# Sample item's new row from the token tiles, expert scratch in pairs of chunks, cache copies in the conveyor

## The chip, the cores and the metric

The kernel runs on the 8 cores of one Trainium2 chip. Every core runs the same program on its own share: 2048 prompt tokens (with a halo of 128 before them) and 16 sample tokens. The metric is the device time of the slowest core in microseconds.

## The reference

One decoder layer. For every token:

```python
xn = rms_norm(h, norm_mix_w)
q, k, v, u, gv = split(xn @ w_in)              # 512, 128, 128, 512, 512 wide
q, k = rope(rms_norm(q)), rope(rms_norm(k))    # 8 query heads, 2 key heads of 64
attn = sink_attention(q, k, v, sinks, mask)    # the 128 latest positions
gm = gelu(u) * (tril(W_s) @ rms_norm(gelu(gv)) + b_s)
h = h + concat(rms_norm(attn), rms_norm(gm)) @ w_out
y = h + peer(rms_norm(h))
```

A sample token has a cache of 128 keys and values. Its attention sees cached positions 1 to 127 and its own new key and value; position 0 of the cache is masked. The outputs `new_k_sample` and `new_v_sample` are the cache moved up by one row, with the new row last.

`peer` scores 128 x 128 experts by 8 product-key heads, takes the 16 best of each head, and sums `gate * gelu(expert_u[e] . xn) * expert_v[e]`. The kernel computes all 16384 experts densely, in 128 chunks of 128, and multiplies by a weight that is zero for experts that were not chosen.

## The kernel before

**The item loop.** Items i = 0 to 17 are the halo, 16 tiles of 128 prompt tokens, and the sample tile (16 rows) at i = 3 (SPOS). Each engine runs `rest(i)` (attention, gate, output projection, the router's scores of item i-1) in step with `front(i+1)` (norm, input projection, rotary). PE, ACT and DVE pass the item to each other by semaphores. SP's program is one ordered list: for each i it loads an item ahead (L334, L335), waits for `h` of item i, stores y (L435), then the transposed tokens XTs (L340) and the scores Ss (L342) of item i-1. ACT may write the scores buffer Sst of the next item only when the store of the last has landed (semaphore S_st). DVE also does the routing of the first four tiles in the gaps of the loop (`fill`), from scores that SP reads back into four buffers Sb (L348).

**The sample item.** SP loads the cache of all 16 sequences to KSj and VSj (L397, L398; row j on partition j). Row 0, which is masked, is to be replaced by the new key and value: SP waits for `qks` of item 3, stores the 16 new rows to the last row of nk_s and nv_s (L400, L401), waits for these stores, and loads them to partition 0 of KSj and VSj (L404, L405). DVE waits for that (`kv_ld`) before it casts both to bf16 (L1101, L1102); PE transposes the keys (L639), multiplies with the queries (L646), ACT takes the exponential (L874), PE multiplies with the values (L653). The other 127 rows of the outputs are copied from the inputs at i = 6 (L393, L394), HBM to HBM, 1016 KB each.

**The casts.** POOL issues 64 casting transfers from HBM to HBM: the f32 expert matrices become bf16 in the scratch UTs and Vs (L507, L508). There are four per item from i = 1 on, each reading 2 MB and writing 1 MB, contiguous. POOL waits for `xn` of the item, at i = 2 also for the cache load (`kv_all`). They share the core's 16 DMA engines with SP's transfers.

**The conveyor.** 768 steps, one per chunk and pass; step n works on chunk n % 128 for up to three tiles at once, and a tile enters every 128/3 steps. Window w is the 42 or 43 steps between two entries: window 0 has one tile and the sample rows (144 columns), window 1 two (256), windows 2 to 15 three (384), window 16 two with the sample rows (272), window 17 one with them (144). A step is `mm1(n)` (L737: eight matmuls of a chunk of UTb with the columns of XTr), ACT's gelu (L964), DVE's weights (L1342, L1345), and two steps later `mm2` (L752, L763: Vb, two matmuls per tile). In window w DVE also builds one-hot matrices of tile w+1 (L1181 to L1185) and routes tile w+3; PE and ACT make the weights WT from them (L693, L903).

Each step needs one chunk of UTb and one of Vb, 256 KB each. Rings of five buffers take them; SP issues `load_u(n)` and `load_v(n)` in each step: the first waits for `act_ps` of step n-5, the second for `mm2` of step n-5. SP's queue is in order, so a wait of one holds all behind it. Scores of tile w+4 are loaded at steps 22, 24, 26, 28 of window w.

Of the kernel before, what the change touches and what calls it, by code (L numbers as in the profile page):

```python
# [18 lines left out]
NS = 16  # L19
# [7 lines left out]
NR, LAG = 5, 2  # L27
# [21 lines left out]
def each(i):  # L49
    return upto(i, 1, 1, 1)  # L50
# [57 lines left out]

class Sems:
# [35 lines left out]
def build_nc():  # L145
# [34 lines left out]
    UT_d = din("UT", [NCH, 128, 1024])  # L180
    V_d = din("Vv", [NCH, 128, 1024])
# [9 lines left out]
    UTs = nc.dram_tensor("UTs", [NCH, 128, 1024], BF16, kind="Internal").ap()  # L191
    Vs = nc.dram_tensor("Vs", [NCH, 128, 1024], BF16, kind="Internal").ap()
# [3 lines left out]
    with contextlib.ExitStack() as top:  # L196
        def pst(name, shape, dt):
# [52 lines left out]
        t, o = place(nc, o, [("UTb0", [128, 1024], BF16), ("Vb0", [128, 1024], BF16), ("XTr", [128, 8, 768], BF16), ("UTb1", [128, 1024], BF16)])  # L250
        T.update(t)
        assert o <= o_late, (o, o_late)
        t, o = place(nc, o_late, [("UTb3", [128, 1024], BF16), ("Vb3", [128, 1024], BF16), ("UTb4", [128, 1024], BF16)])
        T.update(t)
        assert o <= o_small
        t, o = place(nc, o_small, [(f"{x}b{i}", [128, 8, 128], BF16) for x in "AB" for i in range(2)] + [
# [20 lines left out]
        KSj, VSj, KSb, KTs, VSa, PTs, OsT = (T[k] for k in ("KSj", "VSj", "KSb", "KTs", "VSa", "PTs", "OsT"))  # L277
        WT, WS, XTr, hb = (T[k] for k in ("WT", "WS", "XTr", "hb"))
        UTb, Vb, HT = [T[f"UTb{i}"] for i in range(NR)], [T[f"Vb{i}"] for i in range(NR)], [T[f"HT{i}"] for i in range(3)]
# [20 lines left out]
        s = Sems(nc, top, [f"{x}_cast{q}" for x in ("UTs", "Vs") for q in range(4)] + [f"{x}_ld{i}" for x in ("U", "V") for i in range(NR)] + [f"S_ld{i}" for i in range(4)] + [f"XT_ld{i}" for i in range(4)] + [  # L300
            "consts0", "consts", "early", "win0", "win1", "win2", "win3", "wout", "in_ld0", "in_ld1", "in_ld2", "in_ld3", "y_st0", "y_st1",
            "wq0", "wq1", "wq2", "wq3", "skT", "wc_ps", "wc_outA", "wc_outD", "R_ps", "R_out", "S_st", "XT_st",
            "nkp_st", "ks_st", "ks_st2", "kv_all", "kv_ld", "ngv_st",
# [17 lines left out]
        def sync_program(sp):  # L321
# [22 lines left out]
            def load_scores(p, u):  # L344
                m = ORDER[p]
                if p >= 1:
                    sp.wait_ge(s["S_used"], 4 * (p - 1) + u + 1)
                sp.dma_start(out=Sb[u][0:sub_rows(m), :], in_=Ss[128 * m:128 * m + sub_rows(m), u * 512:(u + 1) * 512]).then_inc(s[f"S_ld{u}"], 16)  # L348
# [9 lines left out]
            def load_u(n):  # L358
                if n < NCH:
                    sp.wait_ge(s[f"UTs_cast{n // 32}"], 128)  # L360
                if n >= NR:
                    sp.wait_ge(s["act_ps"], n - NR + 1)
                sp.dma_start(out=UTb[n % NR][:, :], in_=UTs[n % NCH]).then_inc(s[f"U_ld{n % NR}"], 16)

            def load_v(n):
                if n < NCH:
                    sp.wait_ge(s[f"Vs_cast{n // 32}"], 128)
                if n >= NR:
                    sp.wait_ge(s["mm2"], n - NR + 1)
                sp.dma_start(out=Vb[n % NR][:, :], in_=Vs[n % NCH]).then_inc(s[f"V_ld{n % NR}"], 16)  # L370
# [18 lines left out]
            for i in range(1, NT + 2):  # L389
                if i >= 2 and i + NX - 2 <= NT + 1:  # L390
                    load_item(i + NX - 2)
                if i == 6:
                    sp.dma_start(out=nk_s[:, 0:127, :], in_=ck[:, 1:128, :]).then_inc(s["ks_st"], 16)  # L393
                    sp.dma_start(out=nv_s[:, 0:127, :], in_=cv[:, 1:128, :]).then_inc(s["ks_st"], 16)  # L394
                if i == SPOS - 1:
                    sp.wait_ge(s["wc_ps"], 32)
                    sp.dma_start(out=KSj[:, :, :], in_=ck.rearrange("b j c -> j b c")).then_inc(s["kv_all"], 16)  # L397
                    sp.dma_start(out=VSj[:, :, :], in_=cv.rearrange("b j c -> j b c")).then_inc(s["kv_all"], 16)  # L398
                    sp.wait_ge(s["qks"], each(SPOS))
                    sp.dma_start(out=nk_s[:, 127, :], in_=kf[0:NS, :]).then_inc(s["ks_st2"], 16)  # L400
                    sp.dma_start(out=nv_s[:, 127, :], in_=vf[0:NS, :]).then_inc(s["ks_st2"], 16)  # L401
                    sp.wait_ge(s["ks_st2"], 32)
                    sp.wait_ge(s["kv_all"], 32)
                    sp.dma_start(out=KSj[0:1, :, :], in_=nk_s[:, 127:128, :].rearrange("b j c -> j b c")).then_inc(s["kv_ld"], 16)  # L404
                    sp.dma_start(out=VSj[0:1, :, :], in_=nv_s[:, 127:128, :].rearrange("b j c -> j b c")).then_inc(s["kv_ld"], 16)  # L405
                if i == SPOS:
                    sp.wait_ge(s["gvn"], body_items(i))
                    sp.dma_start(out=ngv_s, in_=gvn_f[0:NS, :]).then_inc(s["ngv_st"], 16)
                if i == 5:
                    sp.wait_ge(s["av_ps"], 2 * body_items(SPOS))  # L410
# [8 lines left out]
                if i == NT + 1:  # L419
# [7 lines left out]
                    sp.dma_start(out=XTr[:, :, 496:512], in_=XTs[SMP, :, :, 0:NS]).then_inc(s["XS_ld"], 16)  # L427
                    load_u(1)
                    load_v(1)
                    load_u(2)  # L430
# [1047 lines left out]
```

## Time and profile before

| | us |
|---|---|
| runs shown: median of 3 | 3215.65 |
| lowest, highest | 3059.41, 3432.5 |
| profiled execution | 3057.12 |
| its span, slowest core (core 1) | 3055.6 |
| spans of the cores | 3018.3 to 3055.6 |
| busy: PE, DVE, ACT, POOL | 2499.2, 1645.0, 923.9, 395.6 |

The span reaches from the first to the last instruction of a core. A busy share is an average over stages with different limits, so the profile is read stage by stage: the views of a stretch tell which engine or queue is at work all the time, and the waits tell who ended whose idle time. "SPq" is SP issuing transfers; the landing time of a transfer runs from its issue to its completion.

### The profile page before, as it was taken

Reading aid. Unit: us, or ns where it says so; the run is one execution under the profiler, and the core shown is the slowest. Engines: PE = TensorE matmul, PEld = TensorE weight load, DVE = VectorE, ACT = ScalarE, POOL = GpSimd, SP = SyncE. Lnnn points to the kernel's source line nnn. Section 1 sums busy time; section 2 is a strip of 40 time slices with the busy share of each in tenths; the row PEclk is TensorE's granted clock in tenths of the full one; section 3 lists DMA queues with packets and bytes.
Section 4 is the critical chain, followed back from the end, with each engine's and each line's share of the span. In section 5 each row is a group of like instructions: output and inputs, shape, how many; then the busy total and the mean of one; then the engine's idle time right before and its main releaser. Section 6 shows DMA issues by size and latency. Waiting matters only on the chain.

```text
span 3055.6 us, 51947 instructions; the slowest of 8 cores (3018.3 to 3055.6 us)
## 1 busy us (share of the span) xinstructions
PE 2499.2 (82%) x15144; PEld 1349.3 (44%) x15144; DVE 1645.0 (54%) x4908; ACT 923.9 (30%) x1905; POOL 395.6 (13%) x103
## 2 busy tenths in 40 slices
PE   3626463464546789999999999999999999999998
PEld 1312221222222456555555555555555555555543
DVE  3423563656565777755756656667557554331111
ACT  2413332333333433323323323233223333231111
POOL 1000020303020022202112022022022020000000
PEclk7657676676767799999999999999999999999999
DMA  9899888788862588766766667677667666666778
GB/s 176 124 131 125 147 116 114 139 128 146 126 120 68 169 262 269 210 207 210 215 205 215 207 202 222 205 208 220 198 213 218 207 197 198 207 202 208 223 227 266
DMA packets 288844, 569.40 MB, mean 186 GB/s; under 512 B 60672, under 2 KB 65984, under 8 KB 283920
## 3 DMA queue, kind: packets, MB, share of 16 engines
q1 hardware_dynamic: 279472, 488.49, 52.4%
q0 software_dynamic: 9104, 77.60, 20.9%
q8 instruction: 137, 2.24, 0.3%
q14 instruction: 131, 1.07, 0.1%
HBM read 605.27 MB, written 107.48 MB: 233 GB/s over the span
## 4 chain that ended last, share of the span: by engine, by line
PE 74%; DVE 8%; DMA 6%; issue 5%; ACT 5%; another core or an unknown queue 1%; SPq 1%; DVEq 0%; ACTq 0%; POOL 0%; POOLq 0%
PE p_T L737 28%; PE p_O L763 10%; PE p_M L763 9%; PE p_T L763 4%; PE p_F L763 4%; PE p_F L531 4%; PE p_F L693 4%; PE p_M L680 3%; DMA s_UTb<-UTs 3%; PE p_M L595 2%; PE p_T L595 2%; DMA s_win_b<-win 1%; PE p_T L525 1%; ACT L837 1%
## 5 line engine op out<-in xcount | busy, mean ns | idle before, releaser
L737 PE MATMUL p_T<-s_XTr,s_UTb 128*128 128x384 bf16 (+3 forms) x6144 | 1023.5, 310 | 24.4 <-DMA s_UTb<-UTs 21.2
L964 ACT ACTIVATE s_HT<-p_T 128x384 bf16<-128x384 f32 (+3 forms) x768 | 351.5, 458 | 1425.1 <-PE p_T L737 1425.1
L737 PEld LDWEIGHTS p_T<-s_XTr,s_UTb 128*128 128x128 bf16 x6144 | 581.3, 98 | 455.3 <-issue 51.3
L1345 DVE TENSOR_TENSOR s_HT<-s_HT,s_WT 128x128 bf16<-128x128 bf16 (+2 forms) x1024 | 274.0, 288 | 709.3 <-ACT s_HT L964 708.9
L491 POOL TENSOR_TENSOR s_Ge<-s_iotaf,s_Gd 128x128 f32<-128x128 f32 (+1 forms) x17 | 353.2, 20779 | 1411.9 <-DVE s_Gd L1260 1411.9
L763 PE MATMUL p_O<-s_Vb,s_HT 128*128 128x512 bf16 x1536 | 459.4, 381 | 3.0 <-DVE s_hb L1310 3.0
L763 PE MATMUL p_M<-s_Vb,s_HT 128*128 128x512 bf16 x1280 | 416.9, 379 | 2.5 <-DVE s_hb L1310 2.5
L903 ACT CAST s_WT<-p_F 128x512 bf16<-128x512 f32 x512 | 295.5, 580 | 12.0 <-PE p_F L693 11.7
L763 PE MATMUL p_F<-s_Vb,s_HT 128*128 128x512 bf16 x640 | 242.5, 379 | 2.5 <-DVE s_hb L1310 2.5
L763 PE MATMUL p_T<-s_Vb,s_HT 128*128 128x512 bf16 x640 | 242.6, 379 | 0.0
L525 PE MATMUL p_T<-s_identb,s_xn_b 128*128 128x128 bf16 (+1 forms) x280 | 33.7, 296 | 225.0 <-DVE s_xn_b L986 114.4
L693 PE MATMUL p_F<-s_Ab,s_Bb 128*128 128x128 bf16 x2064 | 202.8, 224 | 17.2 <-ACT s_WT L903 11.5
L763 PEld LDWEIGHTS p_O<-s_Vb,s_HT 128*128 128x128 bf16 x1536 | 134.8, 98 | 150.0 <-issue 43.1
L693 PEld LDWEIGHTS p_F<-s_Ab,s_Bb 128*128 128x128 bf16 x2064 | 159.4, 100 | 76.2 <-issue 21.1
L531 PE MATMUL p_F<-s_win_b,s_xnT 128*128 128x512 bf16 (+3 forms) x552 | 150.7, 445 | 40.2 <-DVE s_xnT L989 34.5
L763 PEld LDWEIGHTS p_M<-s_Vb,s_HT 128*128 128x128 bf16 x1280 | 125.1, 98 | 130.1 <-issue 22.9
L1181 DVE TENSOR_TENSOR s_Ab<-s_iotab,s_slotP 128x1024 bf16<-128x1024 bf16 x256 | 175.1, 684 | 11.5 <-ACT s_slotP L912 5.8
L1185 DVE TENSOR_TENSOR s_Ab<-s_Ab,s_slotP 128x1024 bf16<-128x1024 bf16 x256 | 175.0, 683 | 0.1
L1182 DVE TENSOR_TENSOR s_Bb<-s_iotab,s_slotP 128x1024 bf16<-128x1024 bf16 x256 | 175.0, 684 | 0.0
L680 PE MATMUL p_M<-s_wout_b,s_catT 128*128 128x512 bf16 (+1 forms) x272 | 94.4, 524 | 91.9 <-DVE s_catT L1140 91.9
L525 PEld LDWEIGHTS p_T<-s_identb,s_xn_b 128*128 128x128 bf16 (+1 forms) x280 | 25.8, 134 | 239.8 <-issue 239.8
L1342 DVE TENSOR_TENSOR s_HT<-s_HT,s_WS 128x16 bf16<-128x16 bf16 x128 | 21.0, 164 | 183.0 <-ACT s_HT L964 182.9
(173 smaller groups left out, 2120.4 us busy)
## 6 DMA issues: line engine op xcount, KB each, us to landing
s_UTb<-UTs SPq DMA_DIRECT2D x768, 256.0 KB, 3.9
s_Vb<-Vs SPq DMA_DIRECT2D x768, 256.0 KB, 3.6
UTs<-UT POOLq DMA_DIRECT2D x32, 1024.0 KB, 29.0
Vs<-Vv POOLq DMA_DIRECT2D x32, 1024.0 KB, 35.8
Ss<-s_Sst SPq DMA_DIRECT2D x16, 1024.0 KB, 5.6
s_Sb<-Ss SPq DMA_DIRECT2D x64, 256.0 KB, 4.6
s_xt<-xp SPq DMA_DIRECT2D x17, 512.0 KB, 6.2
y_p<-s_ht SPq DMA_DIRECT2D x16, 512.0 KB, 6.8
```

Source lines behind the costliest of these rows:

```text
L491: pool.tensor_tensor(out=Ge[0:n, :], in0=etile[0:n, :], in1=Gd[0:n, :], op=ALU.pow).then_inc(s["Ge"], 1)
L531: m = pe.matmul(bank[0:Pn, 0:nw], lhsT=xnT[:, dc, 0:Pn], rhs=win_b[:, dc, n0:n0 + nw], start=(dc == 0), stop=(dc == 7))
L680: m = pe.matmul((M0, M1)[half][0:Pn, :], lhsT=catT[:, dc, 0:Pn], rhs=wout_b[:, dc, half * 512:(half + 1) * 512], start=(dc == 0), stop=(dc ...
L693: mm = pe.matmul(bank[:, t * 128:(t + 1) * 128], lhsT=Bb[b][:, tq + t, :], rhs=Ab[b][:, tq + t, :], start=True, stop=True)
L737: mm = pe.matmul(A[:, c0:c1], lhsT=UTb[n % NR][:, dc * 128:(dc + 1) * 128], rhs=XTr[:, dc, base + c0:base + c1], start=(dc == 0), stop=(dc ...
L763: mm = pe.matmul(Acc[m % 3][half][:, :], lhsT=HT[n % 3][:, c0:c1], rhs=Vb[n % NR][:, half * 512:(half + 1) * 512], start=(n == first_step( ...
L903: act.copy(out=dst, in_=bank[:, :].rearrange("p (t i) -> p i t", t=4)).then_inc(s["W_out"], 1)
L964: act.activation(out=HT[n % 3][:, c0:c1], in_=A[:, c0:c1], func=AF.Gelu).then_inc(s["gelu"], 1)
L1181: v.tensor_tensor(out=av, in0=io, in1=i1, op=ALU.is_equal).then_inc(s["aeq"], 1)
L1182: v.tensor_tensor(out=bv, in0=io, in1=i2, op=ALU.is_equal)
L1185: v.tensor_tensor(out=av, in0=av, in1=gg, op=ALU.mult).then_inc(s["onehot"], 1)
L1345: last = v.tensor_tensor(out=hv, in0=hv, in1=WT[:, s0:s1, n % NCH, :], op=ALU.mult)
```

## The change

1. The sample item no longer puts the new row into KSj and VSj. DVE copies the new key and value to `knew` and `vnew`; SP stores these to nk_s and nv_s with no one waiting behind. DVE computes q x k of the new row for each head (`pv`, `pnew`), ACT takes its exponential, DVE multiplies it with the new value and adds both to the denominator and the numerator of the attention. The masked cached row's weight is set to zero (memset of row 0 of PTs), which PE now waits for.
2. The copies of the 127 cached rows move from item 6 to step 17 of windows 5 and 7.
3. The scratch holds pairs of chunks: 128 rows of 2048 elements at a pitch of 2112 (ROW). UTb and Vb become rings of three pairs (NRP); SP loads a pair of U in even and of V in odd steps, 512 KB each.
4. To make room, later tiles are routed from two score buffers and not four (`score_buffer`), loaded at steps 22, 24 of window w-4 and 9, 13 of window w-3. UTb1 lies on two score buffers, so SP waits for `S_used` 16 before it is first loaded.

```diff
-NR, LAG = 5, 2
+NRP, LAG = 3, 2
+ROW = 2048 + 64
...
-    UTs = nc.dram_tensor("UTs", [NCH, 128, 1024], BF16, kind="Internal").ap()
+    UTs = nc.dram_tensor("UTs", [NCH // 2, 128, ROW], BF16, kind="Internal").ap()
...
             def load_scores(p, u):
-                m = ORDER[p]
+                m, b = ORDER[p], score_buffer(p, u)
                 if p >= 1:
-                    sp.wait_ge(s["S_used"], 4 * (p - 1) + u + 1)
+                    sp.wait_ge(s["S_used"], before_in_buffer(p, u))
...
+            def load_u(q):
+                if q < NCH // 2:
+                    sp.wait_ge(s[f"UTs_cast{q // 16}"], 128)
+                if q >= NRP:
+                    sp.wait_ge(s["act_ps"], 2 * (q - NRP) + 2)
+                sp.dma_start(out=UTb[q % NRP][:, :, :].rearrange("p c x -> p (c x)"), in_=UTs[q % (NCH // 2), :, 0:2048]).then_inc(s[f"U_ld{q % NRP}"], 16)
...
+                if q >= NRP:
+                    sp.wait_ge(s["mm2"], 2 * (q - NRP) + 2)
...
-                if i == 6:
-                    sp.dma_start(out=nk_s[:, 0:127, :], in_=ck[:, 1:128, :]).then_inc(s["ks_st"], 16)
-                    sp.dma_start(out=nv_s[:, 0:127, :], in_=cv[:, 1:128, :]).then_inc(s["ks_st"], 16)
...
-                    sp.wait_ge(s["qks"], each(SPOS))
-                    sp.dma_start(out=nk_s[:, 127, :], in_=kf[0:NS, :]).then_inc(s["ks_st2"], 16)
-                    sp.dma_start(out=nv_s[:, 127, :], in_=vf[0:NS, :]).then_inc(s["ks_st2"], 16)
-                    sp.wait_ge(s["ks_st2"], 32)
-                    sp.wait_ge(s["kv_all"], 32)
-                    sp.dma_start(out=KSj[0:1, :, :], in_=nk_s[:, 127:128, :].rearrange("b j c -> j b c")).then_inc(s["kv_ld"], 16)
-                    sp.dma_start(out=VSj[0:1, :, :], in_=nv_s[:, 127:128, :].rearrange("b j c -> j b c")).then_inc(s["kv_ld"], 16)
                 if i == SPOS:
+                    sp.wait_ge(s["kvnew"], 1)
+                    sp.dma_start(out=nk_s[:, 127, :], in_=knew[0:NS, :]).then_inc(s["ks_st"], 16)
+                    sp.dma_start(out=nv_s[:, 127, :], in_=vnew[0:NS, :]).then_inc(s["ks_st"], 16)
...
-                if n >= NR:
-                    load_u(n)
-                    load_v(n)
+                if n >= 2 * NRP and n % 2 == 0:
+                    load_u(n // 2)
+                if n >= 2 * NRP and n % 2 == 1:
+                    load_v(n // 2)
...
-                if k in (0, 2, 4, 6) and w == 0:
+                if k in (0, 2) and w == 0:
                     load_scores(POS[3], k // 2)
-                if k in (22, 24, 26, 28) and w + 4 < NSUB:
+                if k in (9, 13) and w + 3 < NSUB:
+                    load_scores(POS[w + 3], k // 4)
+                if k in (22, 24) and w + 4 < NSUB:
                     load_scores(POS[w + 4], (k - 22) // 2)
...
+                if k == 17 and w == 5:
+                    sp.dma_start(out=nk_s[:, 0:127, :], in_=ck[:, 1:128, :]).then_inc(s["ks_st"], 16)
+                if k == 17 and w == 7:
+                    sp.dma_start(out=nv_s[:, 0:127, :], in_=cv[:, 1:128, :]).then_inc(s["ks_st"], 16)
...
-                    pool.dma_start(out=UTs[k * 4:(k + 1) * 4], in_=UT_d[k * 4:(k + 1) * 4]).then_inc(s[f"UTs_cast{k // 8}"], 16)
+                    pool.dma_start(out=UTs[k * 2:(k + 1) * 2, :, 0:2048].rearrange("c p x -> p c x"), in_=UT_d[k * 2:(k + 1) * 2].rearrange("c p x -> p c x")).then_inc(s[f"UTs_cast{k // 8}"], 16)
...
+                    act.wait_ge(s["pn"], 2)
+                    act.activation(out=pnew[0:NS, :], in_=pnew[0:NS, :], func=AF.Exp, scale=0.125).then_inc(s["pn_ex"], 1)
...
                 if kind == SAMPLE:
-                    v.wait_ge(s["kv_ld"], 32)
+                    v.wait_ge(s["kv_all"], 32)
...
+                    v.wait_ge(s["pn"], 1)
+                    v.tensor_reduce(out=pnew[0:Pn, :], in_=pv[0:Pn, :].rearrange("p (h d) -> p h d", d=64), axis=AX.X, op=ALU.add).then_inc(s["pn"], 1)
...
+                    v.memset(PTs[0:1, :], 0.0).then_inc(s["pt0"], 1)
```

## Rows read from the trace of the kernel before

**Rows 1.** The page, part 2: busy tenths in 40 slices.
```profile
PE   3626463464546789999999999999999999999998
DMA  9899888788862588766766667677667666666778
```

**Rows 2.** The view of the cores: span and mean clock.
```profile
core 1: 3055.6 us, clock 0.891
core 3: 3018.5 us, clock 0.896
```

**Rows 3.** Timeline of PE: the first L737 of core 1 and of core 3.
```profile
1027.48 0.66 PE L737 MATMUL p_T<-s_XTr,s_UTb 128*128 128x144 bf16 x8
...
990.54 0.66 PE L737 MATMUL p_T<-s_XTr,s_UTb 128*128 128x144 bf16 x8
```

**Rows 4.** Windows view, core 1: conveyor windows 0, 2 to 15, and 17.
```profile
core 1: us, PE busy (x) PEld busy (x) DVE busy (x) ACT busy (x) POOL busy (x), PEclk, DMA share, GB/s
1027.50:1123.40 95.90, 80.44 (x640) 42.55 (x639) 68.95 (x262) 30.98 (x80) 20.77 (x1) 0.91 0.82 251
...
1210.60:2864.10 1653.50, 1645.45 (x10055) 911.16 (x10055) 946.58 (x2912) 501.06 (x1049) 228.47 (x11) 1.00 0.69 209
...
2969.00:3050.40 81.40, 71.44 (x518) 32.12 (x515) 13.98 (x86) 12.22 (x42) 0.00 (x0) 1.00 0.84 275
```

**Rows 5.** PE by line in windows 0 and 17: busy, mean ns | idle before, releaser.
```profile
L737 PE MATMUL p_T<-s_XTr,s_UTb 128*128 128x144 bf16 x344 | 30.6, 235 | 10.3 <-DMA s_UTb<-UTs 7.8 <-ACT s_HT L964 2.5
...
L737 PE MATMUL p_T<-s_XTr,s_UTb 128*128 128x144 bf16 x336 | 27.8, 225 | 10.0 <-DMA s_UTb<-UTs 9.7 <-issue 0.2
```

**Rows 6.** The chain that ended last, item loop: start us, us, what.
```profile
168.33 19.77 DMA nv_s<-s_vf
188.90 17.69 DMA s_VSj<-nv_s
...
301.04 8.97 SPq L340
...
491.38 23.38 another core or an unknown queue
```

**Rows 7.** Waits over the run: us in total, times, longest.
```profile
POOL UTs L507 <- DMA s_VSj<-cv: 122.1, 1, 122.1
...
DVE s_VSa L1101 <- DMA s_VSj<-nv_s: 35.4, 1, 35.4
...
ACT s_Sst L859 <- DMA Ss<-s_Sst: 23.5, 1, 23.5
```

**Rows 8.** Timeline of SP around 462 us.
```profile
462.25 0.48 SPq L342 DMA_DIRECT2D Ss<-s_Sst  x1
```

**Rows 9.** DMA view of 440 to 478 us: queues, and issues with landing times.
```profile
q0 software_dynamic: 175, 4.16, 98.7%
q1 hardware_dynamic: 51, 0.21, 1.4%
...
Ss<-s_Sst SPq DMA_DIRECT2D x1, 1024.0 KB, 52.5
```

**Rows 10.** Timeline of POOL at the start, and around the sample item.
```profile
13.53 0.56 POOL L508 DMA_DIRECT2D Vs<-Vv  x1
...
167.64 0.21 DVE L1036 CAST s_ks<-s_kf 16x128 bf16<-16x128 f32 x1
...
170.12 1.23 DVE L1163 TENSOR_TENSOR s_XTo<-p_T,s_nwffn 128x1024 bf16<-128x1024 bf16 x1 [1.26 <-PE p_T L525]
...
206.72 1.25 DVE L1101 CAST s_VSa<-s_VSj 128x2048 bf16<-128x2048 f32 x1 [35.38 <-DMA s_VSj<-nv_s]
...
209.01 0.67 DVE L1053 TENSOR_TENSOR s_gvt<-s_gvg 16x512 f32<-16x512 f32 x1
...
216.17 0.34 ACT L874 ACTIVATE s_PTs<-p_M 128x64 bf16<-128x64 f32 x2
```

**Rows 11.** Windows view of 450 to 460 us, when casts alone run.
```profile
450.00:460.00 10.00, 5.71 (x16) 2.05 (x16) 7.06 (x18) 0.00 (x0) 0.00 (x0) 0.66 0.97 107
```

**Rows 12.** DMA issues over the run: KB each, median us to landing.
```profile
s_UTb<-UTs SPq DMA_DIRECT2D x768, 256.0 KB, 3.9
...
s_Sb<-Ss SPq DMA_DIRECT2D x64, 256.0 KB, 4.6
...
nk_s<-ck SPq DMA_DIRECT2D x1, 1016.0 KB, 14.8
nv_s<-cv SPq DMA_DIRECT2D x1, 1016.0 KB, 22.9
```

More of the change, by code:

```diff
@@ L106, with score_buffer, score_loads, before_in_buffer @@
 FILL = dict([(i, 1 + i % 2) for i in range(5, NT + 1)] + [(NT + 1, 2)])
+def score_buffer(p, u):
+    return u if p < 4 else u % 2
+def score_loads(p, u):
+    return p + 1 if p < 4 else 4 + 2 * (p - 4) + u // 2 + 1
+def before_in_buffer(p, u):
+    if p < 4:
+        return 4 * (p - 1) + u + 1
+    if u >= 2:
+        return 4 * p + u - 1
+    return 4 * (p - 1) + (u + 1 if p == 4 else u + 3)
 class Sems:
@@ L437, in sync_program @@
                     sp.wait_ge(s["nkp_st"], 32)
+                    load_v(1)
+                    load_u(2)
                     load_v(2)
-                    for n in (3, 4):
-                        load_u(n)
-                        load_v(n)
                     sp.dma_start(out=hb[0:NS, :], in_=y_s).then_inc(s["hb_ld"], 16)
@@ L736, in mm1 @@
                 for dc in range(8):
-                    mm = pe.matmul(A[:, c0:c1], lhsT=UTb[n % NR][:, dc * 128:(dc + 1) * 128], rhs=XTr[:, dc, base + c0:base + c1], start=(dc == 0), stop=(dc == 7))
+                    mm = pe.matmul(A[:, c0:c1], lhsT=UTb[q % NRP][:, n % 2, dc * 128:(dc + 1) * 128], rhs=XTr[:, dc, base + c0:base + c1], start=(dc == 0), stop=(dc == 7))
                 mm.then_inc(s["act_ps"], 1)
@@ L751, in mm2 @@
                     for half in range(2):
-                        mm = pe.matmul(Acc[lane][half][0:NS, :], lhsT=HT[n % 3][:, c0:c1], rhs=Vb[n % NR][:, half * 512:(half + 1) * 512],
+                        mm = pe.matmul(Acc[lane][half][0:NS, :], lhsT=HT[n % 3][:, c0:c1], rhs=Vb[q % NRP][:, n % 2, half * 512:(half + 1) * 512],
                                        start=(n in (0, first_step(NSUB))), stop=(n in (first_step(1) - 1, LAST_STEP - 1)))
@@ L762, in mm2 @@
                     for half in range(2):
-                        mm = pe.matmul(Acc[m % 3][half][:, :], lhsT=HT[n % 3][:, c0:c1], rhs=Vb[n % NR][:, half * 512:(half + 1) * 512],
+                        mm = pe.matmul(Acc[m % 3][half][:, :], lhsT=HT[n % 3][:, c0:c1], rhs=Vb[q % NRP][:, n % 2, half * 512:(half + 1) * 512],
                                        start=(n == first_step(m)), stop=(n == first_step(m) + NCH - 1))
@@ L1036, in front @@
                 v.tensor_copy(out=ks[0:Pn, :], in_=kf[0:Pn, :]).then_inc(s["qks"], 1)
+                if kind == SAMPLE:
+                    v.tensor_copy(out=knew[0:Pn, :], in_=kf[0:Pn, :])
+                    v.tensor_copy(out=vnew[0:Pn, :], in_=vf[0:Pn, :]).then_inc(s["kvnew"], 1)
                 if kind != SAMPLE:
@@ L1113, in rest @@
                 fill(FILL.get(i, 0))
+                if kind == SAMPLE:
+                    v.wait_ge(s["kvnew"], 1)
+                    v.wait_ge(s["pn_ex"], 1)
+                    v.tensor_tensor(out=pv[0:Pn, :].rearrange("p (s j d) -> p s j d", s=2, j=4), in0=vnew[0:Pn, :].rearrange("p (s d) -> p s d", s=2).unsqueeze(2).to_broadcast([Pn, 2, 4, 64]),
+                                    in1=pnew[0:Pn, :].rearrange("p (s j) -> p s j", s=2).unsqueeze(3).to_broadcast([Pn, 2, 4, 64]), op=ALU.mult).then_inc(s["pn"], 1)
                 for kv in range(2):
@@ L1120, in rest @@
                     v.wait_ge(s["md"], n_md)
+                    if kind == SAMPLE:
+                        v.tensor_tensor(out=dk, in0=dk, in1=pnew[0:Pn, kv * 4:(kv + 1) * 4], op=ALU.add).then_inc(s["md"], 1)
+                        n_md += 1
+                        v.wait_ge(s["md"], n_md)
                     v.reciprocal(out=dk, in_=dk).then_inc(s["md"], 1)
```

91 lines of the change are left out of this document (47 added, 44 removed).

## The prediction

> **What bounds the kernel now.** The page's slices come first [rows 1]: PE climbs from slice 14 on and is at nine tenths from slice 16, so the run has two halves, the item loop and the conveyor. The spans of the cores come next [rows 2]: the time is that of the slowest core, and core 1 is 37.1 us behind core 3. The first matmul of L737 starts at 1027.48 us on core 1 and at 990.54 on core 3 [rows 3]: 36.9 of the 37.1 us arise ahead of the conveyor, which takes the same 2028 us on both.
>
> The conveyor's stages [rows 4]: in windows 2 to 15 PE is busy 1645.45 of 1653.50 us with the DMA engines at 0.69. Nothing that feeds PE can help there. In window 0 PE is busy 80.44 of 95.90 us and in window 17 71.44 of 81.40, with DMA shares of 0.82 and 0.84. These two stages have few columns per step and still load 512 KB for each, so a late UTb shows: PE waits 7.8 us for it in window 0 and 9.7 in window 17 [rows 5].
>
> In the item loop I read the chain of waits for its long pieces [rows 6]. Two stand out. At 168.33 us the new value row goes to HBM (19.77 us) and comes back at 188.90 (17.69 us); the waits say that DVE lost 35.4 us to it in front of L1101. At 491.38 the chain shows 23.38 us without a name; the waits name it: ACT waited 23.5 us for the store of the scores [rows 7]. That store was issued at 462.25 us [rows 8] and landed in 52.5 us. What held it is in the DMA view of 440 to 478 us [rows 9]: the casts' queue has 98.7% of the engines with 175 packets, that is 38 x 16 x 0.987 / 175 = 3.4 us a packet and 24 KB written in each, while the other queue gets through 51 small ones. A transfer of SP that meets a burst of casts goes ahead one packet at a time between packets of microseconds. The same explains why 8 KB took 19.77 us at 168.
>
> **Part 1, the sample item.** Removed: two row stores, the wait for them, and two row loads in front of DVE's L1101. With them gone DVE can go on when s_XTo of item 2 is done: L1163 starts at 170.12 and takes 1.23 us, L1101 started at 206.72 [rows 10]. The wait is 35.4 us, and PE, ACT and the next item's front stand behind it. What could be late next is the load of the whole cache, kv_all. POOL waited 122.1 us for it [rows 7] after its first casts, whose last issue began at 13.53 us [rows 10]: it landed near 136, 35 us before it is wanted.
>
> Added on the path: two copies of 128 columns (0.21 each, as L1036), the product q x k and its sum over 64 (0.67 each, as L1053, both 512 columns on 16 rows) with 0.17 us between them, and one exponential on ACT (0.34 or less, as L874): 0.42 + 1.34 + 0.17 + 0.34 = 2.3 us [rows 10]. The memset of row 0 and the product with v lie beside PE's transposes of item 4 and the wait for the attention's matmuls. The two extra adds per side (about 0.8 us a side from the same rows) come while ACT still waits for PE's key and query banks; without that cover they would cost 1.6 us. Net: 35.4 - 2.3 = 33.1 us gained, bounds 28 and 35.
>
> **Part 2, the casts.** The scratch has rows of 4096 B at a pitch of 4224, so a cast of 1 MB can no longer be written in pieces of tens of KB: an engine gets 16 pieces of 4 KB. At 107 GB/s for all engines [rows 11], 6.7 each, a piece takes 0.61 us where it took 3.4 on average. SP's transfers then wait 0.6 us and not 3 to 5 between two packets of their own. The store of 462 us has 24 packets per engine ahead of its end (8 rows each of y, XTs and Ss). A small packet takes 38 x 16 x 0.014 / 51 = 0.17 us [rows 9]. At 0.61 + 0.17 us that is 19 us and not 52.5; it would land at 481, and ACT wants it at 491. So I take the whole 23.5 us as gained on the slowest core, bounds 0 and 23.5. The casts themselves move the same bytes. A burst of 4 MB takes 39 us at that rate, and an item about 54 (1027 us less the two stalls, for 18 items): only casts slower by 38% would pace the loop, and I cost them at nothing.
>
> Core 1 lost another 36.9 - 23.5 = 13.4 us against core 3 in the loop, and both lose to issues such as L340's 8.97 us at 301 [rows 6], when SP's queue was full behind a burst. These shrink with the packets too. Between 0 and 13.4 I take 8, since they are many small waits of one kind.
>
> The copies of the caches at item 6 leave the loop. No wait stands there, so nothing is gained.
>
> **Part 3, the conveyor.** 384 pairs of loads of 512 KB replace 768 of 256 KB. Before, U(n+1) is issued behind V(n), which waits for mm2 of step n-5: three steps ahead of its use. After, U(q+1) is issued behind V(q), at mm2 of step 2q-5, which runs in step 2q-3; U(q+1) is wanted in step 2q+2. That is four steps. In window 17 a step has 71.44 / 42 = 1.70 us of PE work. The DMA moved 275 GB/s at a share of 0.84, so 327 at full share, and 512 KB need 1.60 us [rows 4]. PE would just be the bound there, if the loads come evenly. They come in bursts of 1 MB: 3.2 us for the bytes and about 3 us of fixed part (3.9 us landing of 256 KB less 0.8 [rows 12]) are 6.2 us against a lead of 6.8. Nearly all of the 9.7 us of waits goes; I take 8, bounds 0 and 9.7. In window 0 the waits are 7.8 us. But there the four scores loads now come at steps 0, 2, 9 and 13 instead of 0, 2, 4 and 6, since two buffers serve four, and the last two have three steps of 1.9 us to land where 256 KB take 4.6 [rows 12] behind a V pair. I take 4, bounds -6 and 7.8.
>
> In windows 2 to 15 a step lasts 1653.5 / 597.3 = 2.77 us, the lead is 11.1 us and the pair lands in 6.2. The cover is 4.9 us. The two cache copies now stand in the same queue in windows 5 and 7; they landed in 14.8 and 22.9 us under the casts [rows 12], and 1 MB at the loads' rate is 3.2 us. If they hold the queue for 6 us, the pair behind comes about 1 us late, twice: 2 us, bounds 0 and 2 x (22.9 - 4.9) = 36, the near end because no casts run then.
>
> The order ahead of the conveyor (V1, U2 and V2 only behind the last y) asks for 1.5 MB, 5 us, some 35 us ahead of step 2. Hidden.
>
> **Sum.** -33.1 - 23.5 - 8 - 4 - 8 + 2 = -74.6 us. The profiled execution ran 3057.1 us, 1.5 more than its span of 3055.6. That gives 2982.5, I say 2982. The three times shown before are 3059.41, 3215.65 and 3432.5; the profiled execution agrees with the lowest, and the forecast is for that kind of execution, 7% under the median of 3215.65. All percentages are against 3057. About 2% is what a measurement of this kernel can tell from no change.
>
> **Rivals.**
>
> *The packets stay big.* If an engine takes all pieces of a cast's share in one turn, the score store waits as before, and parts of the 8 us stay too: 2982 + 23.5 = 3006, up to 3014. For it: I see the piece size only, not how turns are given. Against: the loads with 2 KB pieces share the engines without such waits. The Trainium skill, page "DMA: Bandwidth & Descriptors", section "Queues, rings and completion order", says that an engine changes queues only at packet bounds and that a packet typically holds 9 to 17 descriptors. With the 16 pieces of a cast in one packet the time would be this rival's 3006; with each piece a packet, it would be mine. Chance 0.17.
>
> *The pairs bring nothing at the two ends.* Bursts of 1 MB miss the 6.8 us, and the scores come late in window 0. Then the 12 us are not gained and up to 6 lost: 2994 to 3000. For it: 6.2 against 6.8 is close. Chance 0.13.
>
> *The pairs are late throughout (slower).* Place: windows 2 to 15, 299 pairs, PE at L737. From a landing of 11.1 us on, each further microsecond of a pair costs 299 us; the gains of 74.6 are eaten at 0.25 us, and 0.5 us gives 2982 + 150 = 3132. The DVE's wait for the third and fourth scores would have the same price per window only. Against: landing would have to be nearly twice 6.2 us, at a DMA share of 0.69. Chance 0.10.
>
> *The sample's gain is given back.* Bursts of casts come 33 us earlier and pile up on those of items 2 and 3; a score store of item 1 to 4 becomes late like that of 491 us, some 15 to 23 us: 2998 to 3005. This needs big packets or slower casts. Chance 0.07.
>
> **Chances.** My forecast 0.53, with its own range 2955 to 2996. Its low side is core 1 coming down to core 3 in full with both ends gaining all: 3020 - 33.1 - 17.5 + 2 = 2971, and some for the loop. The range 2950 to 3035 holds all cases but the slower rival, and leaves a tenth for what no case foresees. Faster by over 2% means under 2996: 0.53 and half of the second rival, 0.60. Slower by over 2%, over 3118: 0.10. Within: 0.30.
>
> **What would show it.** The wait of L1101 is gone and core 1 reaches L737 about 64 us earlier, near 963. Ss lands in about 19 us under casts, and ACT has no wait for it. The casts' queue has 16 data packets per engine and cast. Window 17 lasts 73 us. PE stays over 99% in windows 2 to 15. I am wrong if a wait for Ss stays over 10 us, if the casts need over 51 us an item, or if L737 waits for UTb in windows 2 to 15.

## The result and the profile after

| | before | after |
|---|---|---|
| median of the runs beside each other, us | 3137.53 (4 runs) | 3016.11 (4 runs) |
| lowest, us | 3056.98 | 3012.42 |
| profiled execution, us | 3057.12 | 3012.42 |
| spans of the cores, us | 3018.3 to 3055.6 | 2998.6 to 3010.6 |

The ratio of after to before is 0.9873, with a 95% interval of 0.9841 to 0.9906. The change makes the kernel about 1.3% faster, 44.7 us between the two profiled executions. The forecast was 74.6. (The medians hold executions in which one die ran at a lower clock; the ratio leaves them out.)

The ledger comes first. POOL issues the casts of item i when the norm of item i is done, so the start of each burst is a clock of the loop. The timeline of POOL on the slowest core of before (core 1), first burst lines of items 4, 5, 6, 9 and 10, each with the wait ahead of it:

```profile
223.13 0.49 POOL L507 DMA_DIRECT2D UTs<-UT  x1 [82.29 <-DVE s_xn_b L986]
269.22 0.49 POOL L507 DMA_DIRECT2D UTs<-UT  x1 [44.15 <-DVE s_xn_b L986]
324.75 0.49 POOL L507 DMA_DIRECT2D UTs<-UT  x1 [53.59 <-DVE s_xn_b L986]
...
479.48 0.49 POOL L507 DMA_DIRECT2D UTs<-UT  x1 [36.87 <-DVE s_xn_b L986]
554.56 0.49 POOL L507 DMA_DIRECT2D UTs<-UT  x1 [73.14 <-DVE s_xn_b L986]
```

The same view and bursts of after, on its slowest core (core 0):

```profile
187.92 0.68 POOL L527 DMA_DIRECT2D UTs<-UT  x1 [45.29 <-DVE s_xn_b L1010]
...
233.88 0.68 POOL L527 DMA_DIRECT2D UTs<-UT  x1 [43.26 <-DVE s_xn_b L1010]
...
320.20 0.68 POOL L527 DMA_DIRECT2D UTs<-UT  x1 [83.63 <-DVE s_xn_b L1010]
...
474.90 0.68 POOL L527 DMA_DIRECT2D UTs<-UT  x1 [36.16 <-DVE s_xn_b L1010]
...
525.36 0.68 POOL L527 DMA_DIRECT2D UTs<-UT  x1 [47.77 <-DVE s_xn_b L1010]
```

Read it as differences. Item 4 is 35.2 us ahead. Item 6 is only 4.6 us ahead: between items 5 and 6 nearly all of the sample's gain is lost again. Item 9 is still 4.6 ahead. At item 10 the lead is 29.2: the stall of 491 us [rows 7] is gone. The first L758 follows at 995.47 us (timeline of PE, core 0), against 1027.48 [rows 3]: 32.0. The spans differ by 45.0, so the conveyor brought 13.0. (This sets the slowest core of before against the slowest of after. As means over the eight cores item 6 is 6.0 us ahead, the start of the conveyor 18.9, and the conveyor is 11.3 us shorter.)

**The sample item** does what it was to do. The timeline of DVE, after, core 0: the two products of the new row, then the cast that used to wait 35.4 us:

```profile
168.87 1.23 DVE L1212 TENSOR_TENSOR s_XTo<-p_T,s_nwffn 128x1024 bf16<-128x1024 bf16 x1 [1.27 <-PE p_T L545]
170.01 0.67 DVE L1126 TENSOR_TENSOR s_pv<-s_qs,s_ks 16x512 f32<-16x512 bf16 x1
170.78 0.67 DVE L1129 TENSOR_REDUCE s_pnew<-s_pv 16x8 f32<-16x512 f32 x1
171.43 1.24 DVE L1131 CAST s_VSa<-s_VSj 128x2048 bf16<-128x2048 f32 x1
```

**What took the gain.** The chain that ended last, after, has this at the scores of the sample item (start us, us, what), and the waits of DVE the line below it (us in total, times, longest):

```profile
266.52 44.45 DMA Ss<-s_Sst
311.07 3.55 DMA s_Sb<-Ss
```
```profile
DVE s_Sb L1248 <- DMA s_Sb<-Ss: 45.7, 2, 40.5
```

The store is that of the sample's own scores (16 rows, 128 KB). DVE's first routing fill, placed in item 5, needs scores that SP reads back (Sb) behind it. The store takes 44 us, and DVE stands 40.5 us. Before had the same wait at 9.4 us (waits of DVE, core 1):

```profile
DVE s_Sb L1199 <- DMA s_Sb<-Ss: 15.7, 2, 9.4
```

The DMA view of after, 262 to 312 us, says why (queues: packets, MB, share of the 16 engines; then issues with KB and landing):

```profile
q0 software_dynamic: 1321, 5.07, 89.2%
q1 hardware_dynamic: 1776, 1.35, 10.1%
...
s_Sb<-Ss SPq DMA_DIRECT2D x3, 256.0 KB, 3.8
...
Ss<-s_Sst SPq DMA_DIRECT2D x1, 128.0 KB, 44.4
...
XTs<-s_XTo SPq DMA_DIRECT2D x1, 32.0 KB, 45.0
```

The casts have 89% of the engines. Eight were issued at 136 to 142 us, four at 188, four at 234. The DMA view of 136 to 320 us holds these 16 alone (after, then before):

```profile
q0 software_dynamic: 4352, 16.78, 81.8%
```
```profile
q0 software_dynamic: 768, 16.78, 82.1%
```

81.8% of 184 us are 151 us of all 16 engines, 9.4 for each cast. SP's queue takes another 11.3% of 136 to 300 us, 19 us. From 136 on that is work up to about 305. In the windows view PE is idle from 280 to 310, and in 290 to 300 the DMA share is 1.00:

```profile
290.00:300.00 10.00, 0.00 (x0) 0.00 (x0) 0.00 (x0) 0.00 (x0) 0.00 (x0) 0.50 1.00 106
```

**The stall of 491 us** is gone as forecast. The DMA view of after, 436 to 474 us, against [rows 9]; the store of the scores lands in 24.2 us and not 52.5:

```profile
q0 software_dynamic: 952, 3.70, 83.0%
...
Ss<-s_Sst SPq DMA_DIRECT2D x1, 1024.0 KB, 24.2
```

**The conveyor** in the windows view of after, core 0, windows 0, 2 to 15 and 17, against [rows 4], and its wait for UTb over the run:

```profile
995.50:1084.40 88.90, 74.73 (x629) 41.01 (x639) 68.62 (x262) 30.75 (x80) 20.77 (x1) 0.96 0.82 260
1169.30:2823.20 1653.90, 1635.67 (x9869) 911.28 (x10055) 946.77 (x2912) 501.18 (x1049) 228.48 (x11) 1.00 0.67 210
2927.20:3005.10 77.90, 68.78 (x508) 32.76 (x515) 13.98 (x86) 12.20 (x42) 0.00 (x0) 1.00 0.86 281
```
```profile
PE p_T L758 <- DMA s_UTb<-UTs: 12.3, 13, 2.3
```

PE by line in windows 0 and 17 of after, against [rows 5]:

```profile
L758 PE MATMUL p_T<-s_XTr,s_UTb 128*128 128x144 bf16 x344 | 29.0, 228 | 6.3 <-DMA s_UTb<-UTs 3.8 <-ACT s_HT L988 2.5
...
L758 PE MATMUL p_T<-s_XTr,s_UTb 128*128 128x144 bf16 x336 | 27.8, 226 | 7.7 <-DMA s_UTb<-UTs 7.3 <-issue 0.2
```

Window 0 is 7.0 us shorter, window 1 2.3, window 16 0.9, window 17 3.5, windows 2 to 15 the same. In window 0 the waits for UTb give 4.0 of the 7.0 us. The mean granted clock of the stretch is 0.96 against 0.91 (1.00 is 2.4 GHz), and the matmuls are shorter for it, L758's 228 ns against 235. The eight cores have 0.92 to 0.94 in the first 89 us of the conveyor before and 0.94 to 0.96 after.

### The profile page after: what moved, and what is told of

The parts are those of the page before. It is cut to its first block, busy times and chain, and to the rows that moved or that the text cites. A ratio compares the mean times of both kernels' runs of the same rounds, so it can differ in the third digit from the quotient of the medians.

```text
span 3010.6 us, 50044 instructions; the slowest of 8 cores (2998.6 to 3010.6 us)
## 1 busy us (share of the span) xinstructions
PE 2466.7 (82%) x14881; PEld 1347.0 (45%) x15144; DVE 1647.7 (55%) x4918; ACT 923.9 (31%) x1906; POOL 407.7 (14%) x103
## 3 DMA queue, kind: packets, MB, share of 16 engines
q0 software_dynamic: 23440, 77.60, 21.6%
## 4 chain that ended last, share of the span: by engine, by line
PE 75%; DVE 9%; issue 6%; ACT 5%; DMA 5%; DVEq 0%; SPq 0%; ACTq 0%; POOL 0%; POOLq 0%
PE p_T L758 28%; PE p_O L785 10%; PE p_M L785 9%; PE p_T L785 5%; PE p_F L785 4%; PE p_F L713 4%; PE p_F L551 4%; PE p_M L700 3%; PE p_M L615 2%; PE p_T L615 2%; DMA s_UTb<-UTs 2%; DMA Ss<-s_Sst 2%; DMA s_win_b<-win 1%; PE p_T L545 1%; PE p_M L774 1%
## 5 line engine op out<-in xcount | busy, mean ns | idle before, releaser
L758 PE MATMUL p_T<-s_XTr,s_UTb 128*128 128x384 bf16 (+3 forms) x6144 | 1022.0, 309 | 15.6 <-DMA s_UTb<-UTs 12.3
L758 PEld LDWEIGHTS p_T<-s_XTr,s_UTb 128*128 128x128 bf16 x6144 | 581.4, 98 | 441.5 <-issue 30.7
L785 PE MATMUL p_O<-s_Vb,s_HT 128*128 128x512 bf16 x1446 | 438.9, 380 | 9.8 <-issue 3.0
L785 PE MATMUL p_M<-s_Vb,s_HT 128*128 128x512 bf16 x1214 | 392.1, 379 | 6.4 <-DVE s_hb L1359 2.7
L785 PE MATMUL p_F<-s_Vb,s_HT 128*128 128x512 bf16 x570 | 216.0, 379 | 2.5 <-DVE s_hb L1359 2.5
L551 PE MATMUL p_F<-s_win_b,s_xnT 128*128 128x512 bf16 (+3 forms) x522 | 144.3, 436 | 45.7 <-DVE s_xnT L1013 34.5
L551 PEld LDWEIGHTS p_F<-s_win_b,s_xnT 128*128 128x128 bf16 (+1 forms) x552 | 64.3, 119 | 114.7 <-issue 73.9
```

Source lines behind the costliest of these rows:

```text
L551: m = pe.matmul(bank[0:Pn, 0:nw], lhsT=xnT[:, dc, 0:Pn], rhs=win_b[:, dc, n0:n0 + nw], start=(dc == 0), stop=(dc == 7))
L758: mm = pe.matmul(A[:, c0:c1], lhsT=UTb[q % NRP][:, n % 2, dc * 128:(dc + 1) * 128], rhs=XTr[:, dc, base + c0:base + c1], start=(dc == 0), ...
L785: mm = pe.matmul(Acc[m % 3][half][:, :], lhsT=HT[n % 3][:, c0:c1], rhs=Vb[q % NRP][:, n % 2, half * 512:(half + 1) * 512], start=(n == fir ...
```

## The experiments

Theory: a pile of casts. The loop's first 300 us are bounded by the casts' work on the 16 engines; whatever is saved ahead of that is waited for at the next transfer that someone needs. Rivals: the sample's 1024 pieces of 32 B hold its own scores; the packets' size; the fill's place. Ratios are to the kernel before on the same chip, with their 95% intervals. Kernels of different runs were timed on different chips, so I use places in the loop and the waits as much as the totals.

**The sample's tokens in full rows, and big pieces.** Both leave nothing out; the first writes unused columns besides.

```diff
-sp.dma_start(out=XTs[m, :, :, 0:Pn], in_=XTo[i % 2][:, :, 0:Pn])
+sp.dma_start(out=XTs[m], in_=XTo[i % 2][:, :, :])
```

> The changed kernel, but the store of the sample item's tokens writes all 128 columns (rows of 2 KB, 8 pieces an engine) and not 16 (32 B, 64 pieces an engine). Theory A (the casts' queue and SP's queue take turns piece by piece, about 0.65 us a turn while casts run, so the number of pieces in SP's queue sets the landing): of some 113 pieces an engine ahead of the first score load of item 5, 56 are gone; that load comes 10 to 20 us sooner, the wait of DVE at 274 us falls from 40.5 us to 20 to 30, and the run is 10 to 20 us shorter. Theory B (a transfer of SP just lands when the pile of casts has ended, whatever its pieces): wait and time unchanged.

Ratio 0.9843 (0.9822 to 0.9864), median 3018.08. The store landed in 20.4 us instead of 44.4, but the loads behind it took 26.4 instead of 3.8, and DVE still waited 38.9 us. The small pieces delayed the store, not DVE: what comes next in the chain meets the same full engines. Of the two theories in the expectation neither had both: the store came sooner, as A has it, and wait and time stayed, as B has it.

The second adds to it ROW = 2048 and contiguous casts:

```diff
-pool.dma_start(out=UTs[k*2:(k+1)*2, :, 0:2048].rearrange("c p x -> p c x"), ...)
+pool.dma_start(out=UTs[k*2:(k+1)*2], in_=UT_d[k*2:(k+1)*2])
```

> As the kernel before it in this job, with one more edit: the scratch is not padded and each cast writes 1 MB contiguously, as in the kernel before. If small cast pieces are what let SP's transfers through (my prediction), the 1 MB score store of about 457 us needs some 50 us again and not 24, ACT waits for it 13 to 24 us on some cores, and the wait of DVE at 274 us is back at about 40: 20 to 40 us more than with small pieces. If the piece size of the casts does not matter, both kernels are equal.

1.0014 (0.9994 to 1.0035), median 3076.01: the whole gain is gone. The chain of core 0:

```profile
202.54 57.75 another core or an unknown queue
...
517.86 31.35 another core or an unknown queue
```

The waits of ACT name both as the store of the scores (89.4 us in two waits). The first was issued at 167.48 us and landed in 92.8 (28.2 in after). The wait of some 40 us that was expected in front of the fill did not come (7.4 on this core); ACT's wait took its place. So without the small pieces the rest of the change brings nothing.

**Part 1 alone, and the pairs alone.**

> The kernel before with the sample item's part alone (new row from the token tiles, masked row; copies stay at item 6, single chunks, contiguous casts). If the gain of 34 us is given back at item 5 by the pile of casts, DVE waits about 40 us for the scores there, and the time is within 10 us of the kernel before. If it was the small pieces of the casts that cost the gain, this kernel keeps it and is 30 us or more faster than before. The unnamed stall near 490 us, 13 to 23 us on some cores, should still be there unless the stall at 274 us moves the bursts apart.

1.0084 (1.0053 to 1.0115): slower. Waits of ACT, core 0:

```profile
ACT s_Sst L858 <- DMA Ss<-s_Sst: 58.5, 2, 58.1
```

The store near 165 us stands behind the pile in big pieces, and 58 us are lost where 35 were saved. The expectation had the loss, but at another wait (40 us of DVE in front of the fill, which shows 7.2) and with no cost over before.

> The kernel before with the scratch in padded pairs (small cast pieces, rings of three pairs, two score buffers) and its old sample item; the cache copies stay at item 6. The wait for the two round trips at 168 us stays, but 8 KB should land in under 10 us and not 19.77, so it falls from 35.4 to some 15 to 20 us; the score store of 462 us lands in about 24 us and ACT does not wait for it; the conveyor is 13 us shorter. With no pile moved forward there is no 40 us wait for scores at item 5. Sum against before: 15 to 20 + 13 to 23 on the slow cores + 13: 45 us or more, a time near 3010, as fast as the whole change. If the gain of the whole change came from the sample item, this kernel is only 13 us faster.

0.9812 (0.9624 to 1.0), lowest 3022.76. The interval holds the whole change and no change at all, so the places in the loop must tell: the conveyor starts at 987 to 999 us over the eight cores, at 986 to 995 in after, at 991 to 1027 before. The pairs with the small pieces thus bring nearly all of the change. Waits of DVE, slowest core:

```profile
DVE s_Sb L1221 <- DMA s_Sb<-Ss: 29.1, 2, 23.7
DVE s_VSa L1123 <- DMA s_VSj<-nv_s: 17.1, 1, 17.1
```

Here 17.1 us at the old sample item and 23.7 in front of the fill make 40.8; in after it is nothing and 40.5. Item 6 starts at 318 to 323 us here (cores 0, 1, 3 and 6), at 313 to 320 in after, at 318 to 325 before. With the pile there, part 1 is worth 4.0 us at item 6 (means of the eight cores, 319.2 and 315.2); for the rest it only chooses where the pile is waited for. The expectation had no such wait in front of the fill.

**The pad.** After with ROW = 2048 and the same loop order (partition first).

> The changed kernel without the padding of 64 elements: rows of 4096 B at a pitch of 4096, all else the same. If the pieces of 4 KB come from the order of the loops of the cast (partition first, then chunk) and not from the pad, the casts' queue has the same 272 packets a cast, the landing times are the same, and the time is within 5 us. If the pad is what cuts the pieces, packets fall to 48 a cast and the stores wait as before: 30 us or more slower. The pitch of 4224 makes every other row start off a bound of 256 B: without it the last window could be 1 to 2 us shorter.

0.9831 (0.9698 to 0.9964), still 23440 packets in the casts' queue, still 40.9 us in front of the fill. The loop order of the transfer alone cuts a cast into pieces; the pad is not needed for it. Whether the pad alone would do it too was not run. PE's waits for UTb add up to 17.2 us here and to 12.3 in after, so no gain from the other pitch shows.

**Moving the fill.** The first routing fill goes from item 5 to item 6, once in after and once with full rows.

```diff
-FILL = dict([(i, 1 + i % 2) for i in range(5, NT + 1)] + ...)
+FILL = dict([(i, 2 if i in (6,7,9,11,13,15) else 1) for i in range(6, NT + 1)] + ...)
```

> The changed kernel, but DVE takes the first pieces of routing at item 6 and not 5 (the same number in all, 136 steps, a few more per item later). The scores of tile 0 still come at 311 us; DVE wants them only near 318. If the 40 us at 274 us are a wait for data that nothing else in the item needs, they are gone and the run is 30 to 38 us shorter, near 2980. If DMA itself holds up the items (their inputs or stores), another wait takes the place of this one and the time stays within 10 us.

0.9873 (0.9684 to 1.0062). A miss: the wait did not go. ACT now waits up to 26.2 us for a store of the scores, then DVE 52.9 for the loads. The pile accounts for it, though no run isolates this: the casts of item 6 are issued at 282.59 us and not at 320.20 (core 0), while the older ones still run; 20 x 9.4 = 188 us of casts from 136 on, with SP's transfers between, last beyond 324. In the windows view the DMA share is 0.98 until 350 us; the store of the sample's scores lands in 53.3 us and the loads behind it in 33.6.

> Both edits: routing from item 6 and the sample item's tokens stored in rows of 2 KB. The scores of tile 0 then land near 290 to 315, with more room to 318. Equal to the kernel before it in this job within 5 us if that one has no wait left there; better by up to 10 if some cores still wait.

0.9757 (0.9658 to 0.9856), median 3005.88, with 22.5 us left in front of the fill.

**Moving the casts** is the direct test. First, item 3 issues none and items 10 and 14 issue six:

```diff
-for k in (2 * i - 2, 2 * i - 1):
+first, done = done, done + {SPOS: 0, 10: 3, 14: 3}.get(i, 2)
+for k in range(first, done):
```

> The changed kernel, but item 3 issues no casts: all later ones move back by one item, and items 10 and 14 issue six instead of four. If the wait of 40.5 us at 274 us comes from the pile of casts of items 2 to 5 (16 MB from 136 us on, 9.9 us each), it is gone or under 8 us, and the run is some 33 us shorter, near 2982. If it comes from the many small pieces alone, it stays above 20 us. The risk is a new wait at items 10 and 14: under 10 us.

0.9824 (0.9772 to 0.9876). The store at 268 us lands in 11.9 us and the loop is 31 us ahead at item 6 (core 0), but behind the burst of six the loads of scores take 46 us (near 527), and DVE waits 20.3. Six at 9.4 us are 56 us of work in an item of 51. The wait went where the theory said it would, and a new pile took part of the gain. So the next kernel keeps four everywhere:

```diff
+g = i if i < SPOS else i - 1
-for k in (2 * i - 2, 2 * i - 1):
+for k in (2 * g - 2, 2 * g - 1) if i != SPOS else ():
...
+# k = 30, 31 behind power(3)
```

> The changed kernel, in which item 3 issues no casts, each later burst of four is issued one item later, and the last four go out behind the last item. Theory (pile of casts): the 40.5 us wait of DVE for the scores of item 5 exists because the casts issued by 136, 140 and 188 us keep the 16 DMA engines full until about 300; with four casts of 9.9 us fewer the store and the loads that follow it land in under 20 us and the wait is under 5 us. The earlier run with late casts gave that, but new waits of 20 to 41 us behind its two bursts of six; here no burst has more than four, so these must be missing too, the slowest core starts the conveyor near 960 and the time is near 2980. Rival (the wait moves): whatever order the casts have, the loop needs the same transfers in the same time; a wait of 20 us or more for Ss or Sb comes up at another item, and the time is 3000 to 3015. The last four casts end some 40 us behind the start of the conveyor's window 0, where their load on the DMA could cost PE up to 10 us.

0.9773 (0.9756 to 0.979), median 2991.35, clearly below the change alone (0.9841 to 0.9906, on another chip). DMA view, 255 to 300 us, core 0, then the waits of DVE:

```profile
Ss<-s_Sst SPq DMA_DIRECT2D x1, 128.0 KB, 12.9
```
```profile
DVE s_Sb L1253 <- DMA s_Sb<-Ss: 15.0, 3, 8.9
```

Item 6 starts at 285 to 289 us (the same four cores), and the first L763 at 963.73 on the slowest core, 31.7 us earlier than in after. The wait that was to be under 5 us is 8.9, and the lowest time is 2987.32, where near 2980 was expected. The span falls by only 24.0, as the conveyor takes 7.7 us more: the wait for UTb is 18.2 instead of 12.3 us, and the rest is not explained.

> The same with the sample's tokens stored in rows of 128 columns. Theory (pile of casts): 0 to 10 us below the run without it, since the 1024 pieces of 32 B then no longer stand ahead of the scores at 266 us: 2970 to 2980. Rival (the wait moves): equal to the kernel with full rows alone, 3003 to 3018.

> Full rows for the sample's tokens, the last four casts behind the last item, and the routing fills from item 6 instead of 5, all three together. Theory (pile of casts): the wait that the fills put onto the scores of item 5 is already gone with the casts of item 3 moved, so the fills bring nothing more: within 6 us of the run without them. Rival (the wait moves): each of the three brings its own part, and this one is below 2970.

0.9764 (0.9745 to 0.9784) and 0.9758 (0.9742 to 0.9774). Neither the full rows nor the later fills bring more once the pile is gone. (For the full rows 2970 to 2980 us was expected; the lowest is 2987.29.) The first of the three is the version to keep: 2.3% under before.

**No casts at all in items 2 to 9** (eight per item from 10 on, twelve in the last).

> The changed kernel, in which items 2 to 9 issue no casts and items 10 on issue eight each (the last twelve). It measures the item loop without casts from the end of the first burst (about 50 us) to item 9. Theory (pile of casts): without them items 4 to 9 take their own pace of about 51.5 us each and no wait for Ss or Sb is over 5 us; the norm of item 9, at which POOL issues its burst at 525 us in the changed kernel, is done near 484. Rival (the loop is bound by its own transfers or engines there): it stays within 10 us of 525. From item 10 on the casts pile up, eight at 9.9 us in each item of 51, so the whole run is longer than 3012, by up to 200 us, and its end is not compared.

Timeline of POOL, core 0, the burst of item 10:

```profile
485.83 0.74 POOL L529 DMA_DIRECT2D UTs<-UT  x1 [89.36 <-DVE s_xn_b L1012]
```

That is 39.5 us ahead of after (525.36; the expectation's "item 9" is this burst). With the casts of item 3 moved it is 493.62, so all casts that are left cost the loop 8 us up to there. The longest wait for scores before that burst is 1.3 us. The second half shows the price of a pile: 1.0412 in all, and a store of the scores that ACT waits 170.8 us for.

**Was the 35.4 us the trip's?** The same order of casts with the old sample item, with the pairs and in the kernel before:

> The pairs and the small pieces with the old sample item (the new row by way of HBM, the cached rows copied at item 6), and item 3 without casts, each later burst one item later, the last four behind the last item. With the run that has the same casts and the new sample item it gives the worth of part 1 when no pile stands at item 5. In the kernel with the casts of item 3, part 1 was worth 10 us: item 6 was reached at 318 to 323 us without it and at 313 to 320 with it. Theory (pile of casts; the wait of L1101 costs the old sample item some 17 us under small pieces, less the 2.3 us that part 1 adds): item 6 is reached near 302 and not at 285 to 289, and the time is 12 to 17 us over 2991, thus 3003 to 3008. Rival (part 1 is worth its 33 us, as forecast): item 6 near 320, 3020 to 3024. Second rival (part 1 is worth nothing here either, the loop makes it up): 2985 to 2995.

0.9767 (0.9732 to 0.9802), as good as with the new sample item within the interval. Item 6 starts at 293 to 298 us (the same four cores), where 302 was expected and part 1 has 285 to 289: part 1 is worth some 8 us in the loop. The three times of 2995.65 to 3006.2 us lie between the theory's 3003 to 3008 and the second rival's 2985 to 2995. Waits of DVE, slowest core:

```profile
DVE s_VSa L1128 <- DMA s_VSj<-nv_s: 7.3, 1, 7.3
```

> The kernel before, with only the order of the casts changed: item 3 issues none, each later burst one item later, the last four behind the last item. The casts stay contiguous, in pieces of tens of KB. Theory (pile of casts): the 35.4 us in front of L1101 are mostly the pile too, so this wait falls to under 20 us with no change to the sample item, and item 6 is reached some 20 us before the 323 us of before, near 303. The big pieces remain, so the stall at 491 (a store of scores under a burst) may stay on some cores: 3015 to 3040 in all, against 3004 for the same order with small pieces. Rival (the trip over HBM is the cost): the wait stays at 30 us or more, item 6 within 6 us of 323, and the time within 10 us of before.

Lowest 3014.14 us, where the kernel before had 3040.10 beside it, and no interval. Waits of DVE and ACT, slowest core (core 7), and its chain:

```profile
DVE s_VSa L1106 <- DMA s_VSj<-nv_s: 6.0, 1, 6.0
...
ACT s_Sst L864 <- DMA Ss<-s_Sst: 22.2, 1, 22.2
```
```profile
166.46 6.17 DMA nv_s<-s_vf
173.44 1.92 DMA s_VSj<-nv_s
...
455.56 22.07 another core or an unknown queue
```

This settles the step. Nothing but the order of 64 casts is changed; the trip over HBM takes 6.17 and 1.92 us where it took 19.77 and 17.69 [rows 6], and the wait in front of the sample's cast falls from 35.4 to 6.0 us (over the eight cores from 34.8 to 39.0 down to 5.5 to 9.7). Of the 35.4, some 29 were the pile and no more than some 6 the trip, as item 2's casts still run when it starts. Item 6 starts at 286 to 293 us over the eight cores, against 318 to 325 before. The stall that was at 491 us stays, 22 us, now at 456; the kernel with the same order and the small pieces has at most 0.7 us of it. Not tried: this order with the new sample item and big pieces. From the wait of 6.0 us that is left, part 1 could save no more than that there.

## Why the prediction missed

The forecast was 2982, its own case 2955 to 2996, faster by over 2% with 0.60. The kernel came out 1.3% faster, inside the range of 2950 to 3035 and inside "within 2%", which had 0.30.

| term | forecast | measured, slowest core |
|---|---|---|
| sample item | -33.1 | -4.6 (items 6 and 9) |
| stall of 491 us | -23.5 | -24.6 (items 9 to 10) |
| small waits of the loop | -8 | -2.8 (item 10 to the conveyor) |
| conveyor | -10 | -13.0 |
| sum | -74.6 | -45.0 |

**The sample item** is the step that failed. Its instructions cost what was said, and the wait of 35.4 us is gone. But the bound of 28 to 35 read the wait as the trip's own time, and "what could be late next" was asked only of the load of the cache. The casts were costed at nothing by an average (39 us in an item of 54), while twice as many, eight, are issued near 136 us, 75 us of work by the 9.4 us measured, and the queue is still full at 266. On the average there is room; in the first 300 us there is none, and moving an item 33 us ahead moves its scores into the pile. The rival "The sample's gain is given back" had the mechanism and the place (a store of scores of item 1 to 4; it is that of item 3), but a price of 15 to 23 us instead of 30.6 (35.2 less 4.6), the condition of big packets or slower casts, and a chance of 0.07. Slices 1 to 4 of the DMA row [rows 1], up to 306 us, show 9, 8, 9 and 9 tenths. That was the sign to weigh: where the engines are full, a wait for a transfer is a wait for bytes.

**The small pieces** worked as argued: 272 packets in the casts' queue for each cast instead of 48 (23440 and 9104 in all, 64 casts), 17 per engine, which fits 16 of data and one more. The store lands in 24.2 us where the estimate was 19: for the 24 turns that the prediction counted, 1.0 us each and not 0.78. The Trainium skill says that a packet typically holds 9 to 17 descriptors ("DMA: Bandwidth & Descriptors", "Queues, rings and completion order"). By the prediction's reckoning, a cast's 16 pieces in one packet would have kept the stall; the stall is gone, so the trace speaks for turns of single pieces or of a few, though it does not show the turns themselves. The reason given for the pieces does not hold as said: the loop order makes them without the pitch.

**The 8 us of small waits** did not come on the slowest core; core 3, which had the fewest stalls before, reaches the conveyor at 987.01 against 990.54. The guess that core 1's other 13.4 us were one kind with the stall was too much: before, core 1 is 6.4 us behind core 3 at items 6 and 9 already, 31.0 at item 10, and 36.9 at the conveyor.

**The conveyor.** That its sum came out near (13.0 for 10) is in part luck. Window 0 gave 7.0 where 4 was taken; its waits for UTb gave just the 4, and most of the rest came with the higher granted clock, which was in no term. Windows 1 and 16, in no term either, gave 3.2. Window 17 gave 3.5 where 8 was taken, and lasts 77.9 us and not 73: the waits for UTb fell from 9.7 to 7.3 us only. The pair was to land in 6.2 us against a lead of 6.8; in this window the median is 6.5, and the chain shows three pairs of 7.4 to 9.9 us. Windows 2 to 15 lost 0.4 us, so the cache copies and the pairs are hidden, as said, and the slower rival is out. (PE's busy time there is 98.9% and not over 99; 186 of 10055 matmul records are missing, and its waits for UTb there are 0.2 us.)

**The start of the conveyor near 963 us** was forecast for this kernel. It came at 995.47, and with four casts moved at 963.73: the forecast was that of a kernel with no pile.

## What to carry to other kernels

Before a wait for a transfer is priced as a gain, ask what fills the DMA engines at that time: add up the queued work (here 9.4 us per cast of 1 MB written) from its first issue, and see when the queue runs dry. If a wait lies ahead of that, removing it moves the loss to the next transfer that someone needs; take bytes out of that stretch first. Here, moving four of 64 casts was worth more than rebuilding the sample item, and bulk transfers in small pieces made the ones beside them land sooner.

## What the runs showed of the hardware

- A cast from HBM to HBM of 1 MB written takes 9.4 us of all 16 engines in the pile, in 272 packets as in 48 (81.8 and 82.1% of 184 us for 16). For the 44 casts behind it these are 9.0 and 8.7 us (58.0% of 680 us and 53.7% of 710). Small pieces cost next to nothing in the casts themselves. POOL needs 0.68 us to issue one instead of 0.49.
- Beside contiguous casts a store of 1 MB of scores took up to 93.7 us, beside casts in small pieces 28.2 at the same place.
- A store of 128 KB behind 32 KB in pieces of 32 B landed in 44.4 us under casts, and in 20.4 when these 32 KB were 256 KB in full rows.
- The copies of the caches, 1016 KB from HBM to HBM each, landed in 8.7 and 9.9 us in the conveyor (14.8 and 22.9 under the casts before), beside loads of 512 KB that landed in 5.7. PE waited 0.2 us for UTb in all of windows 2 to 15.
